# MoE output of a hybrid layer: plain scatter to four rows per token, summed per tile at the end, in place of the accumulating scatter

## The edit

Each slot now carries a third number, which of the token's four choices it is, so that the send goes to row 4 x token + choice of a new HBM tensor `y_rows` (2048 x 1024) and nothing is added on the way. `total_rows` keeps only the residual part. At the end SP loads for each tile `total_rows` (0.5 MB) and four rows per token of `y_rows` (2 MB) into free parts of SBUF, and DVE adds the four rows to the tile before it adds `ple`.

```diff
+        y_rows = nc.dram_tensor("y_rows", (SEQ * TOPK, D), F32, kind="Internal").ap()
...
+        def y_in(t):
+
+            if t == NT - 1:
+                return XA[:, :, :].rearrange("p a n -> p (a n)").rearrange("p (k n) -> p k n", k=TOPK)
+            tile = (0, 2, 9)[t]
+            return W[:, tile * TW:(tile + 2) * TW].rearrange("p (k n) -> p k n", k=TOPK)
...
             for t in range(NT):
                 sp.dma_start(X1[:, t, :], total_rows[t * P:(t + 1) * P, :]).then_inc(ld_total[t], 16)
+                sp.dma_start(y_in(t), y_rows[t * P * TOPK:(t + 1) * P * TOPK, :].rearrange("(p k) n -> p k n", k=TOPK)
+                             ).then_inc(ld_total[t], 16)
                 if t == 1:
                     sp.dma_start(LN2[:, 0, :], ln2_g.partition_broadcast(P)).then_inc(ld_ln, 16)
                     sp.dma_start(LN2[:, 1, :], ln2_b.partition_broadcast(P)).then_inc(ld_ln, 16)
...
-                last = mm(bank[1][:, 5 * NE:10 * NE], where[:, n, :], who[:, n, :],
+                last = mm(bank[1][:, 5 * NE:11 * NE], where[:, n, :], who[:, n, :],
...
             V.tensor_tensor(who.rearrange("p n (v e) -> p n v e", e=NE),
-                            work.unsqueeze(2).to_broadcast([P, n_tk, 5, NE]),
-                            parts_of.unsqueeze(3).to_broadcast([P, n_tk, 5, NE]), ALU.mult)
+                            work.unsqueeze(2).to_broadcast([P, n_tk, 6, NE]),
+                            parts_of.unsqueeze(3).to_broadcast([P, n_tk, 6, NE]), ALU.mult)
...
-            V.tensor_copy(slots[:, :, 0:1], word[0].unsqueeze(2))
+            link(V.tensor_copy(slots[:, :, 0:1], word[0].unsqueeze(2)))
+            link(V.scalar_tensor_tensor(word[0], word[0], float(TOPK), found[:, 2, :], ALU.mult, ALU.add))
             V.tensor_copy(slots[:, :, 1:2], word[0].unsqueeze(2))
...
             for t in range(NT):
-                dve.wait_ge(ld_total[t], 16)
+                dve.wait_ge(ld_total[t], 32)
+                row, y = X1[:, t, :], y_in(t)
+                for k in range(TOPK):
+                    link(V.tensor_tensor(row, row, y[:, k, :], ALU.add))
                 add_ple(t)
...
-                G.indirect_dma_start(total_rows, bass.IndirectOffsetOnAxis(to.bitcast(U32), 0),
+                G.indirect_dma_start(y_rows, bass.IndirectOffsetOnAxis(to.bitcast(U32), 0),
                                      y_few if few else y_t, None,
-                                     bounds_check=SEQ - 1, oob_is_err=False, compute_op=ALU.add
-                                     ).then_inc(y_sent, 16)
+                                     bounds_check=SEQ * TOPK - 1, oob_is_err=False).then_inc(y_sent, 16)
```

More of the change, by code:

```diff
@@ L56 @@
 C_TOKEN = C_COUNT + P
-C_TOTAL = C_TOKEN + 32
+C_TOTAL = C_TOKEN + 48
 def constants():
@@ L83, in constants @@
     c[:, C_COUNT:C_COUNT + P] = np.arange(P)
-    c[:, C_TOKEN:C_TOKEN + 32:2] = np.arange(NT * TOPK) // TOPK + 1
-    c[:, C_TOKEN + 1:C_TOKEN + 32:2] = r[:, None]
+    c[:, C_TOKEN:C_TOKEN + 48:3] = np.arange(NT * TOPK) // TOPK + 1
+    c[:, C_TOKEN + 1:C_TOKEN + 48:3] = r[:, None]
+    c[:, C_TOKEN + 2:C_TOKEN + 48:3] = np.arange(NT * TOPK) % TOPK
     c[:, C_FIRST:C_FIRST + NE] = np.where(np.arange(NE) % 2 == 0, FEW, P)
@@ L103, in payload @@
         t[:, tt, :, 0] = tok[:, None]
-        t[:, tt, :, 1] = tok[:, None]
+        t[:, tt, :, 1] = tok[:, None] * TOPK + np.arange(TOPK)
     return t.reshape(P, NT * TOPK * 4)
@@ L247, in hybrid_layer @@
         y_few = QK[0:FEW, 2:4, :].rearrange("p a n -> p (a n)")
-        parts_of = C[:, C_LEVEL + 384:C_LEVEL + 424].bitcast(BF16).rearrange("p (n v) -> p n v", v=5)
+        parts_of = C[:, C_LEVEL + 640:C_LEVEL + 688].bitcast(BF16).rearrange("p (n v) -> p n v", v=6)
         left = C[:, C_LEVEL + 424:C_LEVEL + 440]
@@ L252, in hybrid_layer @@
         word = [C[:, C_LEVEL + 504 + 32 * j:C_LEVEL + 536 + 32 * j] for j in range(2)]
-        who = PT[:, 0:3, :].rearrange("p a n -> p (a n)").bitcast(BF16)[:, 0:16 * 5 * NE].rearrange(
+        who = PT[:, 0:3, :].rearrange("p a n -> p (a n)").bitcast(BF16)[:, 0:16 * 6 * NE].rearrange(
             "p (n w) -> p n w", n=NT * TOPK)
@@ L1706, in _ @@
             link(V.tensor_copy(topf[:, :, :], topi[:, :, 0:TOPK]))
-            V.tensor_copy(parts_of[:, :, 0:2], C[:, C_TOKEN:C_TOKEN + 32].rearrange("p (n v) -> p n v", v=2))
+            V.tensor_copy(parts_of[:, :, 0:3], C[:, C_TOKEN:C_TOKEN + 48].rearrange("p (n v) -> p n v", v=3))
             V.tensor_tensor(gate[:, :, :], topv[:, :, 0:TOPK], topv[:, :, 0:1].to_broadcast([P, NT, TOPK]),
@@ L1726, in _ @@
             V.tensor_copy(pay[:, :, 2:3].bitcast(F32), gate_f)
[L1727 to L1731, removed]
+            link(V.tensor_copy(parts_of[:, :, 3:4], gate_f))
+            link(V.tensor_tensor(left.unsqueeze(2), gate_f, parts_of[:, :, 3:4], ALU.subtract))
+            link(V.tensor_copy(parts_of[:, :, 4:5], left.unsqueeze(2)))
+            link(V.tensor_tensor(left.unsqueeze(2), left.unsqueeze(2), parts_of[:, :, 4:5], ALU.subtract))
+            V.tensor_copy(parts_of[:, :, 5:6], left.unsqueeze(2))
             link(V.tensor_tensor(work, onehot, gate_f.to_broadcast([P, n_tk, NE]), ALU.mult))
@@ L1779, in _ @@
             dve.wait_ge(pos_mm, 2)
-            found = bank[1][:, 5 * NE:10 * NE].rearrange("p (v e) -> p v e", e=NE)
+            found = bank[1][:, 5 * NE:11 * NE].rearrange("p (v e) -> p v e", e=NE)
             link(V.tensor_scalar(word[1], found[:, 0, :], 0.5, float(SKIP), ALU.is_lt, ALU.mult))
@@ L1784, in _ @@
             link(V.scalar_tensor_tensor(word[0], word[0], -float(P), word[1], ALU.add, ALU.add))
-            V.tensor_copy(slots[:, :, 0:1], word[0].unsqueeze(2))
+            link(V.tensor_copy(slots[:, :, 0:1], word[0].unsqueeze(2)))
+            link(V.scalar_tensor_tensor(word[0], word[0], float(TOPK), found[:, 2, :], ALU.mult, ALU.add))
             V.tensor_copy(slots[:, :, 1:2], word[0].unsqueeze(2))
-            link(V.tensor_copy(word[1], found[:, 4, :]))
-            link(V.tensor_tensor(word[1], word[1], found[:, 3, :], ALU.add))
-            V.tensor_tensor(slots[:, :, 2:3].bitcast(F32), word[1].unsqueeze(2), found[:, 2, :].unsqueeze(2),
+            link(V.tensor_copy(word[1], found[:, 5, :]))
+            link(V.tensor_tensor(word[1], word[1], found[:, 4, :], ALU.add))
+            V.tensor_tensor(slots[:, :, 2:3].bitcast(F32), word[1].unsqueeze(2), found[:, 3, :].unsqueeze(2),
                             ALU.add).then_inc(slots_ready, 1)
```

## What the kernel has to compute

```python
ffn = moe(x, ...)      # top-4 of 32 experts, clamped SwiGLU, 1024 -> 2x1024 -> 1024
#   y = segment_sum(yb * gate, token): each token gets the sum of its four gated expert rows
ple = sigmoid(x @ w_ple_gate + b) * (p @ w_ple_proj)
x = layer_norm(DEEPNORM_ALPHA * x + ffn + ple, ln2_g, ln2_b)
```

## The kernel as it stood

| | |
|---|---|
| median of 3 runs (lowest to highest) | 1669.62 us (1666.68 to 1670.87) |
| the profiled execution: its own time, its span | 1670.64 us, 1668.8 us |
| busy share PE, DVE, ACT, POOL | 91%, 78%, 63%, 36% |
| DMA moved, mean rate | 466.41 MB, 279 GB/s |
| HBM read, written | 452.87 MB, 21.63 MB |
| mean granted clock of PE (1 is full) | 0.952 |
| chain that ended last: PE, DVE, DMA | 56%, 16%, 15% |

### Its profile

How to read it: one execution, slowest core, us unless ns; L and a number is a source line. 1 busy time by engine, 2 the same in 40 slices (tenths; PEclk the granted TensorE clock), 3 DMA queues, 4 the chain that set the end, 5 groups by cost and what they waited for, 6 DMA issues and landing times.

```text
span 1668.8 us, 20520 instructions
## 1 busy us (share of the span) xinstructions
PE 1518.4 (91%) x6772; PEld 1120.8 (67%) x6772; DVE 1300.9 (78%) x1052; ACT 1056.1 (63%) x879; POOL 594.3 (36%) x161
## 2 busy tenths in 40 slices
PE   5998986989977699999998999999989999899987
PEld 3775656984333477777776776777767777677763
DVE  5257725533283699999998999999989999899954
ACT  3235354241110678987987888788878887798843
POOL 0000202000000016667652466265733576146613
PEclk8999997999987799999999999999999999999999
DMA  7311013101226789999999999999999999999943
GB/s 249 110 51 51 1 43 116 44 1 63 92 87 234 289 342 416 396 409 404 404 391 388 400 409 381 381 407 385 399 390 384 408 391 380 392 394 400 401 167 128
DMA packets 98331, 466.41 MB, mean 279 GB/s; under 512 B 13122, under 2 KB 13634, under 8 KB 65092
## 3 DMA queue, kind: packets, MB, share of 16 engines
q1 hardware_dynamic: 91124, 449.10, 67.9%
q0 software_dynamic: 7168, 16.79, 4.1%
HBM read 452.87 MB, written 21.63 MB: 284 GB/s over the span
## 4 chain that ended last, share of the span: by engine, by line
PE 56%; DVE 16%; DMA 15%; issue 7%; ACT 4%; SPq 2%; DVEq 0%; ACTq 0%
DMA W<-in_w_down_dram 14%; PE PS L888 11%; DVE WR L1853 9%; PE PS L893 5%; PE PS L940 5%; PE PS L518 4%; PE PS L964 4%; PE PS L771 3%; PE PS L516 3%; PE PS L796 2%; PE PS L948 2%; PE PS L649 1%; ACT QKR L1308 1%; PE PS L660 1%; PE PS L917 1%
## 5 line engine op out<-in xcount | busy, mean ns | idle before, releaser
L1853 DVE TENSOR_TENSOR WR<-W,w_hi 128x2048 fp32r<-128x2048 f32 x383 | 854.7, 2285 | 30.5 <-ACT w_hi L1342 30.1
L1342 ACT ACTIVATE w_hi<-W 128x2048 fp32r<-128x2048 f32 x383 | 721.7, 1915 | 129.4 <-PE PS L888 55.0
L2043 POOL COPY g_idx<-slots 128x1 int32 (+1 forms) x16 | 133.1, 8317 | 162.5 <-DMA total_rows<-QK,d_few 79.4
L903 PE MATMUL PS<-w_hi,xh 128*128 128x512 f32 x512 | 143.3, 402 | 15.2 <-ACT w_hi L1342 15.2
L908 PE MATMUL PS<-WR,xh 128*128 128x512 f32 x512 | 147.6, 410 | 8.7 <-DVE WR L1853 4.0
L2043 POOL COPY g_few<-slots 64x1 int32 (+1 forms) x16 | 60.2, 3764 | 266.2 <-DMA total_rows<-ET,d_idx 102.0
L2058 POOL DMA_INDIRECT total_rows<-ET,d_idx x16 | 121.2, 7576 | 88.5 <-ACT ET L1325 87.2
L888 PE MATMUL PS<-w_hi,xh 128*128 128x512 f32 x512 | 139.8, 395 | 0.0
L888 PE MATMUL PS<-w_hi,xl 128*128 128x512 f32 x512 | 137.8, 391 | 0.0
L893 PE MATMUL PS<-WR,xh 128*128 128x512 f32 x512 | 137.3, 390 | 0.0
L908 PEld LDWEIGHTS PS<-WR,xh 128*128 128x128 f32 x512 | 90.8, 189 | 56.2 <-DVE WR L1853 40.3
(11 more groups left out here) (366 smaller groups left out, 2413.6 us busy)
## 6 DMA issues: line engine op xcount, KB each, us to landing
W<-in_w_gate_up_dram SPq DMA_DIRECT2D x256, 1024.0 KB, 19.6
W<-in_w_down_dram SPq DMA_DIRECT2D x128, 1024.0 KB, 20.9
W<-in_w_in_dram SPq DMA_DIRECT2D x6, 2048.0 KB, 9.4
W<-in_w_out_dram SPq DMA_DIRECT2D x1, 4096.0 KB, 12.9
W<-in_w_ple_gate_dram SPq DMA_DIRECT2D x2, 2048.0 KB
XA<-in_xT_dram SPq DMA_DIRECT2D x4, 512.0 KB, 7.1
W<-in_w_in_dram SPq DMA_DIRECT2D x4, 512.0 KB, 7.8
QK<-in_x_dram SPq DMA_DIRECT2D x1, 2048.0 KB, 7.8
```

The lines of the kernel that those rows point to most:

```text
L903: last = mm(bank[n], xh[:, k, :], w_hi[k % HI_SLOTS][:, n * 512:(n + 1) * 512], start=False, stop=False)
L1342: A(w_hi[k % HI_SLOTS][:, :], raws[k], ACT.Copy).then_inc(hi_ready, 1)
L1853: V.tensor_tensor(lows[k], raws[k], w_hi[k % HI_SLOTS][:, :].bitcast(F32), ALU.subtract).then_inc(lo_ready, 1)
L2043: G.tensor_copy(idx, tokens).then_inc(gi_ready, 1)
```

## Expected

The prediction took DMA to bound the late expert loop and DVE's adds the final stage: 1669.6 - 9 (loop) + 16 (18 more at the end, less 2 for the last scatter) = 1676.6, taken as 1677 us, range 1656 to 1692.

## On the chip

| | before | after |
|---|---|---|
| median of 5 runs (lowest to highest) | 1668.55 us (1666.68 to 1670.87) | 1658.54 us (1658.29 to 1663.30) |
| profiled span | 1668.8 us | 1657.9 us |
| DMA moved | 466.41 MB | 474.80 MB |
| start of the first send, of the last send | 619.5, 1622.3 us | 614.6, 1593.3 us |

A forecast was written before the change was run, and what follows sets the result against it.

The forecast's parts named there:

- Late in the loop the weight stream, not DVE or PE, sets the pace: Expert loop: DMA engines are never free, so weight loading limits late turns and accumulating scatters compete with it.
- The loop gains 9 us by plain sends: Expert loop: plain stores free at most 26 us of DMA time, partly where DVE limits; taken as 9 us less.
- strongest rival: Whole kernel: accumulation costs nearly 26 us, all on the path, GpSimd collisions add little, 1656 us; any faster outcome had 0.27.
- The final stage costs 18 us more, and a last plain send gives 2 back: After the last send: waiting for loads, adds and GpSimd collisions cost 18 us more; a sooner last scatter saves 2 us.
- The loads keep ahead: Final stage: loads of the tiles' rows stay ahead of DVE's work, and PE falls off the path.
- Adds meet GpSimd's operations: Final stage: two GpSimd operations per tile meet the next tile's adds, 3 to 4.7 us more for tiles 1 to 3.

## Afterwards

### Why the prediction was wrong

The main cause of the measured outcome: the accumulating scatter took twice the DMA time of a plain one in a loop whose DMA engines are always busy. Taking out the add, and nothing else, brought the kernel before from 1670.73 to 1646.16 us and its expert loop from 1002.8 to 976.3 us. In the whole change the loop gained 24.1 us, the new final stage gave back 18.1, and the part before the loop was 4.9 us shorter in the profiled run: 10 us faster in all (1668.55 to 1658.54 us).

- **"Late in the loop the weight stream, not DVE or PE, sets the pace": right.** In a late 69 us stretch of the kernel before, the DMA share was 1.00 with DVE busy for 63.38 us. In the changed kernel, with plain sends, the same stretch has DVE at 67.22 us. Sending each row twice, both plain, brought the time back to 1670.64 us.
- **"The loop gains 9 us by plain sends": this step failed.** It gained 24.1 us after the change and 26.5 us with the add alone taken out. The prediction had the right bound, at most 26 us, from the slow software queue (68 us for 16.79 MB), and gave nearly the whole of it to its strongest rival (1656 us), but cut it to 9 in its sum for two reasons. First, it could not divide the queue's time between gathers and sends. The runs do: one more plain send of each row adds 68 - 46 = 22 us, so the gathers take about 24 us and accumulating sends about 45 us, twice the 22 us of plain ones. Of the 26 us of excess the add's part was 22, and plain sends and gathers keep the other 4. Second, it took DMA time saved in turns that DVE limits as lost. It was not. From 675 to 744 us DVE, which splits every weight, was busy for 68.97 us of 69 before and after the change, and the DMA, at a share of 1.02 both times, moved 403 GB/s before and 411 after: more weights arrived than before at the same use. The sends of the experts with up to 128 rows follow each other 63.2 us apart from 733.2 to only 859.6 us before the change, and from 728.2 to 1044.4 us after it. That the weights loaded ahead are what put the first waits off is the reading of these numbers; no run isolates it. The loop gained 2 to 4 us more than the add's own 22 us of DMA time, which is less than runs of one kernel differ by (the kernel before took 1664.20 to 1676.51 us).
- **"The final stage costs 18 us more, and a last plain send gives 2 back": right.** It took 64.6 us in place of 46.5, 18.1 us more against 16 forecast (18 less the 2). A tile costs 12.75 us in place of the forecast 13. Leaving only the adds out brought the stage to 46.35 us. With plain sends the first load was issued 3.2 us after the last send, and with the add kept in the changed kernel 5.8 us after it, in a stage of 66.8 us. In the old final stage, where PE sets the pace, a plain last send gave 0.2 us (46.3 against 46.5).
- **"The loads keep ahead": right.** In the changed kernel DVE waits for a load at the first tile only. With the adds left out it waits for PE at the last tile, not for the 2 MB of its rows.
- **"Adds meet GpSimd's operations": right.** Two of four adds take 3.26 us instead of 1.24 in each of tiles 1 to 3, 4.0 us a tile, where 3 to 4.7 was forecast. By the Trainium skill (SBUF — State Buffer, section Who interferes with whom) a DVE instruction with two inputs in SBUF contends with a GpSimd instruction that reads SBUF. The trace agrees: tile 0, with GpSimd idle, adds in 5.01 us and the others in 9.05 us.

The sum with the measured terms, -24.1 + 18.1 = -6.0 us, leaves 4.9 us of the profiled difference in the part before the first send. A kernel with the same code up to there, without the final adds, had its first send 7.7 us later (622.3 against 614.6). Its granted clock from 100 to 300 us was 0.90, that of the kernel before 0.90 as well, and that of the changed kernel 0.95. So that part varies from run to run by more than 4.9 us and goes with the clock; it was profiled once for each kernel, too little to say whether the change has any part in it.

That the measured 1658.54 us lies close to the rival's 1656 us is in part luck. The rival had the accumulation cost nearly 26 us, which came close, but also had GpSimd's operations add little, while they added 4.0 us in each of three tiles. The 4.9 us before the loop, which the prediction did not have, stand in for part of that.

Why an accumulating send takes more is not shown. The Trainium skill (DMA: Bandwidth & Descriptors, section Rules for kernel authors) says that the accumulate reads its destination and writes it later. Twice the time, 45 against 22 us, fits that, but the profile counts 452.87 MB read from HBM with the add and without it, so it does not show the reading, and no run here separates the reading from the adding.

### What to carry to other kernels

When the DMA engines are full, look at what each queue takes of their time per byte, not at the bytes, and count a saving there in full even if another engine is the limit in some turns, as long as the DMA stays busy in them: here it was, and the loop gained 24 us of at most 26. An accumulating scatter here cost twice a plain one. Moving its sum to the end trades that against adds behind the last send, where nothing covers them: here 16 adds, half of the last 12 of them drawn out beside GpSimd, gave back 18 us of the 24 us gained, while the loads they needed cost nothing that could be seen.

### What the runs showed of the hardware

- The bytes do not show the accumulation: with and without the add the page has 466.41 and 466.40 MB moved, 452.87 MB read from HBM and 21.63 MB written, and 7168 packets on the software queue. Only the queue's share of time, 4.1% against 2.8%, tells them apart.
- The instruction on GpSimd that issues a send is shorter without the add: the median for an expert with up to 128 rows goes from 1881 to 1012 ns when only the add is taken out.
- DVE's adds and GpSimd's operations lengthen each other where both have their inputs in SBUF: an add takes 3.26 us in place of 1.24, and a GpSimd operation beside it 3.20 to 3.33 us, where it took 2.34 before.
